# Streaming encoder trunk: the input stage's copies and roundings change engines, and 44 table steps go to GpSimd

## The chip, the cores and the metric

One core of one Trainium2 chip runs the kernel. The metric is the device time of one execution in microseconds (us).

## The reference, cut to what matters

One layer of a streaming encoder for 1024 new frames and 64 later frames (1088 rows of 1024 channels), all in fp32:

```python
h = rmsnorm(x, norm_mix_g)          # x * rsqrt(mean(x*x) + eps) * g
z = h @ w_in                        # (1088, 1024) @ (1024, 5640): pooling, SSM, q, k, v, forget, gates
lam_bar = exp(lam * dt)             # per group and state; its powers stand in a table
x = x + (sum_b sigmoid(gate_b) * (mixer_b(z) @ w_branch_b)) @ w_out
x = x + (silu(conv(h2 @ w_up)_gate) * conv(...)_val) @ w_down ;  y = rmsnorm(x, g_final)
```

The change touches the very beginning, where x is read, turned and multiplied by the first columns of w_in, and one step of the SSM table.

## The kernel before

Rows of x are channels on the partitions after turning: eight blocks of 128 channels (KD = 8) by 1088 tokens (T). A product in fp32 is made of three passes (`three_pass`): each operand is split into a rounded high part (fp32r) and a low part, and TensorE adds high*high, high*low (x), low*high. With 8 blocks a group of columns is 24 matmuls. The tokens are cut in three column groups (GROUPS: 364, 364, 360), one PSUM bank each. PSUM has eight banks: `tr` is banks 0 and 1, `acc[0]` banks 2 to 4, `acc[1]` banks 5 to 7.

The entry stage (`entry_engines`) runs over JOBS (q0 to q3, k0, f, k1, ...), each of which but "f" and "m" takes one weight tile of 128 columns (TILES). `group(i, t, g)` is 24 matmuls of job i, weight tile t and column group g. GpSimd prepares the weight tiles: multiply by the gain (L1221), wait until the tile two before has been used (tile_mm), round (L1225), low part (L1227, w_split). VectorE scales a finished job's banks into z (`scaled`, L1520, semaphore evac).

The input is turned ahead of and among the first job's groups. For each of nine blocks of tokens (TOK: eight of 128, one of 64): SP loads it (L1089, four buffers), TensorE makes eight transposes into one of two pairs of banks, `by_k[j % 2]` (L1244: tr, or acc[1]'s first two), ScalarE squares it with a sum for the norm (L1376), and copies the banks to xr (L1378, x_out). VectorE rounds xr to hh (L1481, x_hi) and forms hl = xr - hh (L1483, x_lo). From block 2 on, TensorE waits for x_out of the block two before. ScalarE's queue issues the loads of the first two weight tiles (L1370), SP's those of the later ones (L1093). TensorE's order: turns 0 to 4, group (0,0,0) once x_lo is 3, turns 5 to 8, group (0,0,1), the broadcast of the inverse norms (ones times a diagonal, L1285, into acc[1]), group (0,0,2), then job 1. ScalarE copies the broadcast to inv_b (L1386, inv_done), on which job 1 waits since it uses the same banks. Job 1 is followed by small transposes (L1339).

A second piece of work runs on VectorE between the jobs' steps, in an order written out by hand (`slot(i)` and calls of `tables`): the SSM tables, 128x32 values a step, each waiting for the one before. `vector_square(dve, 4)` stands ahead of slot(5) and squares the unit vector (c1, s1) four times, eleven steps each. Its result is used by `vector_turns(dve, (1, 2))` behind slot(5). slot(5) scales job f and copies k0's turned frames (L1536, tok_out), on which TensorE's turning of k0's last frames (L1261) waits.

Of the kernel before, what the change touches and what calls it, by code (L numbers as in the profile page):

```python
# [21 lines left out]
KD = D // P  # L22
# [218 lines left out]
class SsmTables:  # L241


    def __init__(self, carve, sem, lam_ps, cx_ps, cy_ps):
# [13 lines left out]
        self.steps_done = 0  # L258
# [123 lines left out]
    def vector_factors(self, dve):  # L382
# [24 lines left out]
        self.tt(dve, fi[:], fi[:], den[:], ALU.mult)  # L407

# [5 lines left out]
    def vector_square(self, dve, times):  # L414
        lre, lim, dt, fr, fi, den, ea, turn, c1, s1, t1, t2, t3 = self.small
        for _ in range(times):
            self.tt(dve, t1[:], c1[:], c1[:], ALU.mult)
            self.tt(dve, t2[:], s1[:], s1[:], ALU.mult)
            self.tt(dve, t3[:], c1[:], s1[:], ALU.mult)
            self.tt(dve, c1[:], t1[:], t2[:], ALU.subtract)  # L420
            self.ts(dve, s1[:], t3[:], 2.0, ALU.mult)
            self.renorm(dve, c1[:], s1[:])
# [4 lines left out]
    def vector_turns(self, dve, ns):  # L427
        rc, rs = self.turns()
        c1, s1 = self.small[8], self.small[9]
        if 1 in ns:  # L430
            self.step(dve, dve.memset(rc[:, :, 0:1], 1.0))
            self.step(dve, dve.memset(rs[:, :, 0:1], 0.0))
            self.step(dve, dve.tensor_copy(rc[:, :, 1], c1[:]))
            self.step(dve, dve.tensor_copy(rs[:, :, 1], s1[:]))
# [539 lines left out]
def entry_engines(nc, m, io, sem, entry):  # L974


    with ExitStack() as ctx:
# [27 lines left out]
        with ExitStack() as shared:  # L1005
# [55 lines left out]
                acc[1][:, 0:2].rearrange("p b (k c) -> p (b k) c", c=P)]  # L1061
        vecs = [
# [22 lines left out]
        def sync(sp):  # L1085
# [8 lines left out]

            for j in range(4):
                load_x(j)
            for j in range(4, 9):
                sp.wait_ge(x_turned, j - 3)
                sp.wait_ge(sq_done, j - 3)
                load_x(j)  # L1100
# [107 lines left out]
        def gpsimd(pool):  # L1208
# [9 lines left out]
            for t in range(len(TILES)):  # L1218
                a = t % 2
                pool.wait_ge(w_ld[a], 16 * (t // 2) + 16)  # L1220
                pool.tensor_tensor(m.raw[:, a], m.raw[:, a], gain, ALU.mult).then_inc(w_scaled, 1)  # L1221
                if t >= 2:
# [10 lines left out]
        def tensor(pe):  # L1233
# [4 lines left out]
            def turn_x(j):  # L1238
                c0, cn = TOK[j]
                pe.wait_ge(x_ld[j % 4], 16 * (j // 4) + 16)  # L1240
                if j >= 2:
                    pe.wait_ge(x_out, j - 1)
# [4 lines left out]
            def group(i, t, g):  # L1247
                a, b = i % 2, t % 2
                return three_pass(pe, acc[a][:, g, 0:GROUPS[g][1]], (lambda k: m.wh[:, b, k], lambda k: m.wl[:, b, k]),
                                  (lambda k: m.hh[:, k], lambda k: m.hl[:, k]), GROUPS[g])  # L1250
# [22 lines left out]
            for j in range(5):  # L1273
# [3 lines left out]
            group(0, 0, 0)  # L1277
            for j in range(5, 9):
                turn_x(j)
            pe.wait_ge(x_lo, 6)  # L1280
            group(0, 0, 1)
            pe.wait_ge(diag_done, 9)
            pe.wait_ge(x_out, 8)
            for g, (c0, cn) in enumerate(GROUPS):
                mm = pe.matmul(acc[1][:, g, 0:cn], m.ones[:], diag[:, c0:c0 + cn], start=True, stop=True)  # L1285
            mm.then_inc(bc_done, 1)
            pe.wait_ge(x_lo, 9)
            group(0, 0, 2).then_inc(tile_mm, 1)

            for i, job in enumerate(JOBS):  # L1290
# [6 lines left out]
                else:  # L1297
                    pe.wait_ge(inv_done, 3)
                if kind == "f":
# [67 lines left out]
        def scalar(act):  # L1367
            act.dma_start(grow[:], io["norm_mix_g"][0].rearrange("(k p) -> k p", p=P)).then_inc(g_ld, 16)
            for t in range(2):
                act.dma_start(m.raw[:, t], columns(t)).then_inc(w_ld[t], 16)  # L1370
            act.wait_ge(const, 5)
            for j, (c0, cn) in enumerate(TOK):
                act.wait_ge(x_ld[j % 4], 16 * (j // 4) + 16)
                if j:
                    act.wait_ge(sq_done, j)
                act.activation(junk[0:cn], xtok[0:cn, j % 4], ACT.Square, accum_out=ss[0:cn, j:j + 1]).then_inc(sq_done, 1)  # L1376
                act.wait_ge(x_turned, j + 1)
                act.activation(xr[:, :, c0:c0 + cn], by_k[j % 2][:, :, 0:cn], ACT.Copy).then_inc(x_out, 1)  # L1378
# [6 lines left out]
            for g, (c0, cn) in enumerate(GROUPS):  # L1385
                act.activation(m.inv_b[:, c0:c0 + cn], acc[1][:, g, 0:cn], ACT.Copy).then_inc(inv_done, 1)  # L1386
# [80 lines left out]
        def vector(dve):  # L1467
# [9 lines left out]
            dve.tensor_copy(m.gain1[:], acc[0][:, 0, 0:KD]).then_inc(g_out, 1)  # L1477
            for j, (c0, cn) in enumerate(TOK):
                x, hi = xr[:, :, c0:c0 + cn], m.hh[:, :, c0:c0 + cn]
                dve.wait_ge(x_out, j + 1)  # L1480
                dve.tensor_copy(hi, x).then_inc(x_hi, 1)  # L1481
                dve.wait_ge(x_hi, j + 1)
# [1531 lines left out]
```

## Time and profile before

| what | value |
|---|---|
| median of 3 runs | 1903.46 us (1899.62, 1903.46, 1903.72) |
| the profiled execution | 1899.79 us, its span 1898.00 us |
| mean granted TensorE clock | 0.993 |
| TensorE busy | 1854.0 us (98%) |
| VectorE, GpSimd, ScalarE busy | 1193.7 (63%), 807.0 (43%), 433.0 us (23%) |

Times in the rows are microseconds from the start of the span. In a row in order of time stand: start, length, engine, line, operation, output<-input, shape, count, and in brackets the idle time of the engine before it and what ended it. PE is TensorE, DVE VectorE, ACT ScalarE, POOL GpSimd, SPq SyncE's queue. A row can merge several instructions (xN). The granted clock is a share of 2.4 GHz. A matmul's recorded length is about twice its pitch, since two are in flight.

### The profile page before, as it was taken

To read this page: it belongs to the slowest core of one execution; us is meant where nothing else is said; L and a number is where in the kernel's file an instruction comes from. 1 tells how busy PE (TensorE), PEld (TensorE's weight loads), DVE (VectorE), ACT (ScalarE), POOL (GpSimd) and SP (SyncE) were. 2 spreads that over 40 slices of the span, in tenths; PEclk is the share of its full clock that TensorE was granted. 3 is DMA by queue.
4 is the path that set the end of the run, shared out by engine and by line. 5 is a ranking of instruction groups with operands and counts; after the bars stand their busy time and mean duration, and the time that the engine had idled before them with its cause. 6 is when DMAs were issued, how large, how long until landed. Compare 5 with 4: busy or idle time off the path is not lost. (4 is left out here: it accounts for less than half of the span.)

```text
span 1898.0 us, 28823 instructions
## 1 busy us (share of the span) xinstructions
PE 1854.0 (98%) x11323; PEld 1804.3 (95%) x11323; DVE 1193.7 (63%) x1820; ACT 433.0 (23%) x812; POOL 807.0 (43%) x461
## 2 busy tenths in 40 slices
PE   7999999999999999999999999999999999999997
PEld 6989999999989898999999999999999999999997
DVE  6788653888875545542673667557557557557556
ACT  4210123556641111140010231111111111111113
POOL 4434444333356446322232454625625625625520
PEclk8999999999999999999999999999999999999999
DMA  8634829676625454356441111101101101101102
GB/s 271 186 126 129 264 106 261 159 189 172 173 83 144 116 118 100 68 219 229 137 163 45 35 54 56 56 22 55 55 22 55 55 22 55 52 26 55 45 23 97
DMA packets 221950, 203.97 MB, mean 107 GB/s; under 512 B 58306, under 2 KB 200622, under 8 KB 221155
## 3 DMA queue, kind: packets, MB, share of 16 engines
q1 hardware_dynamic: 205650, 170.46, 31.6%
q10 hardware_dynamic: 16208, 32.25, 4.8%
q8 instruction: 62, 1.02, 0.2%
q14 instruction: 30, 0.24, 0.0%
HBM read 138.44 MB, written 59.77 MB: 104 GB/s over the span
## 5 line engine op out<-in xcount | busy, mean ns | idle before, releaser
L154 PE MATMUL bank<-act_hi,w_hi 128*128 128x364 f32 (+1 forms) x2544 | 849.1, 334 | 8.5 <-DVE act_lo L1483 3.7
L154 PE MATMUL bank<-act_lo,w_hi 128*128 128x364 f32 (+1 forms) x2544 | 839.1, 330 | 0.0
L154 PE MATMUL bank<-act_hi,w_lo 128*128 128x364 f32 (+1 forms) x2544 | 838.6, 330 | 0.0
L154 PEld LDWEIGHTS bank<-act_hi,w_hi 128*128 128x128 f32 x2544 | 480.5, 189 | 15.2 <-issue 9.2
L154 PEld LDWEIGHTS bank<-act_lo,w_hi 128*128 128x128 f32 x2544 | 480.3, 189 | 0.8
L154 PEld LDWEIGHTS bank<-act_hi,w_lo 128*128 128x128 f32 x2544 | 480.0, 189 | 0.0
L2769 DVE SCALAR_TENSOR_TENSOR conv<-up_raw,cw,conv 128x1090 f32<-128x1090 f32 x86 | 179.9, 2092 | 63.8 <-ACT up_raw L2655 33.5
L2452 POOL CAST w_hi<-w_raw 128x1024 fp32r<-128x1024 f32 x44 | 47.5, 1079 | 356.9 <-PE bank L154 351.8
L154 PE MATMUL bank<-ffn_hi,down_hi 128*128 128x364 f32 (+1 forms) x528 | 174.0, 330 | 0.7 <-DVE up_raw L2803 0.5
L154 PE MATMUL bank<-ffn_lo,down_hi 128*128 128x364 f32 (+1 forms) x528 | 173.0, 328 | 0.0
L154 PE MATMUL bank<-ffn_hi,down_lo 128*128 128x364 f32 (+1 forms) x528 | 172.7, 327 | 0.0
L2792 DVE TENSOR_TENSOR xt<-bank,xt 128x364 f32<-128x364 f32 (+1 forms) x240 | 113.4, 527 | 76.9 <-PE bank L154 76.3
L2761 DVE TENSOR_TENSOR up_raw<-bank,n_inv 128x364 f32<-128x364 f32 x129 | 58.0, 505 | 139.8 <-PE bank L154 139.6
L953 POOL CAST w_hi<-w_raw 128x1024 fp32r<-128x1024 f32 x36 | 46.0, 1278 | 201.2 <-PE bank L154 200.3
L2443 POOL TENSOR_TENSOR w_raw<-w_raw,vec 128x1024 f32<-128x1024 f32 x44 | 116.0, 2635 | 17.1 <-PE bank L154 13.0
L2454 POOL TENSOR_TENSOR w_lo<-w_raw,w_hi 128x1024 fp32r<-128x1024 f32 x44 | 109.4, 2487 | 3.5
L154 PEld LDWEIGHTS bank<-ffn_hi,down_hi 128*128 128x128 f32 x528 | 99.1, 188 | 1.4 <-DVE up_raw L2803 0.8
L154 PEld LDWEIGHTS bank<-ffn_lo,down_hi 128*128 128x128 f32 x528 | 99.4, 188 | 0.0
L154 PEld LDWEIGHTS bank<-ffn_hi,down_lo 128*128 128x128 f32 x528 | 99.0, 188 | 0.0
L2660 ACT ACTIVATE last<-up_raw 128x2 f32 (+1 forms) x86 | 13.4, 204 | 360.3 <-DVE up_raw L2762 355.5
L955 POOL TENSOR_TENSOR w_lo<-w_raw,w_hi 128x1024 fp32r<-128x1024 f32 x36 | 92.9, 2580 | 2.9
L1225 POOL CAST w_hi<-w_raw 128x1024 fp32r<-128x1024 f32 x20 | 24.7, 1236 | 147.8 <-PE bank L154 147.7
(302 smaller groups left out, 2462.6 us busy)
## 6 DMA issues: line engine op xcount, KB each, us to landing
w_raw<-in_w_up SPq DMA_DIRECT2D x44, 512.0 KB, 3.8
w_raw<-in_w_in SPq DMA_DIRECT2D x42, 512.0 KB, 4.8
gate<-gate_scratch ACTq DMA_DIRECT2D x24, 544.0 KB, 3.8
w_raw<-in_w_down SPq DMA_DIRECT2D x22, 512.0 KB, 3.3
gate_scratch<-gate_out ACTq DMA_DIRECT2D x48, 182.0 KB, 2.7
w_raw<-in_w_branch SPq DMA_DIRECT2D x12, 512.0 KB, 3.9
kh<-kh_scratch SPq DMA_DIRECT2D x16, 336.0 KB, 7.4
kl<-kl_scratch SPq DMA_DIRECT2D x16, 336.0 KB, 8.2
```

Source lines behind the costliest of these rows:

```text
L154: mm = pe.matmul(out, w(k), x(k)[:, c0:c0 + cn], start=first and k == ks[0] and n == 0, stop=last and k == ks[-1] and n == 2)
L953: pool.tensor_copy(m.wh[:, a], m.raw[:, a]).then_inc(s.w_hi, 1)
L955: pool.tensor_tensor(m.wl[:, a], m.raw[:, a], m.wh[:, a].bitcast(F32), ALU.subtract).then_inc(s.w_split, 1)
L1225: pool.tensor_copy(m.wh[:, a], m.raw[:, a]).then_inc(w_hi, 1)
L2443: pool.tensor_tensor(m.raw[:, a], m.raw[:, a], by_channel(m.vec[:, 8:16]), ALU.mult).then_inc(*pool_did.mark(f"sc_{blk}"))
L2452: pool.tensor_copy(hi[:, a], m.raw[:, a]).then_inc(*pool_did.mark(f"hi_{blk}"))
L2454: pool.tensor_tensor(lo[:, a], m.raw[:, a], hi[:, a].bitcast(F32), ALU.subtract).then_inc(*pool_did.mark(f"lo_{blk}"))
L2660: ins = act.activation(by_tile(last[:, n], 2)[:, bass.ds(f, 1)], up[:, a, c0:c0 + 2].unsqueeze(1), ACT.Copy)
L2761: dve.tensor_tensor(up[:, a, HP + c0:HP + c0 + n], acc[a][:, g, 0:n], inv[:, c0:c0 + n], ALU.mult)
L2769: dve.scalar_tensor_tensor(out=cv[:, a], in0=up[:, a, t:UP - 2 + t], scalar=m.cw01[:, bass.ds(f + 44 * t, 1)], in1=cv[:, a], op0=ALU.mult, ...
L2792: ins = dve.tensor_tensor(m.xt[:, d, c0:c0 + cn], acc[d % 2][:, g, 0:cn], m.xt[:, d, c0:c0 + cn], ALU.add)
```

## The change

VectorE, no longer ScalarE, copies the turned block from PSUM to xr; ScalarE rounds xr to hh; VectorE forms hl directly out of PSUM, minus hh, one block behind its copy. TensorE waits for x_lo, no longer x_out, before it uses a pair of banks again. SP loads the first weight tile ahead of x and the second behind four blocks of x; ScalarE's queue no longer loads weights. A small Square at the start brings ScalarE's table load forward. Group (0,0,0) is cut in four quarters that stand between turns 3 to 7; two groups of job 1 stand ahead of the broadcast, which goes to three other banks (`spread`), and the third stands behind group (0,0,2). `pool_square` does the 44 squaring steps on GpSimd in two halves, behind the gain multiply of weight tiles 6 and 7, with its temporaries in c_rows; VectorE waits for all 44 (square_step) at the head of `vector_turns`. The diff, cut:

```diff
@@ -255,7 +255,7 @@
         self.act_did = Steps(sem("tab_act_did"), ["exp_dt", "exp_re", "exp_chunk", "sin"])
-        self.steps_done = 0
+        self.steps_done, self.squares_done, self.square_step = 0, 0, sem("tab_square")
 
@@ -405,21 +405,38 @@
         self.tt(dve, fi[:], fi[:], den[:], ALU.mult)
+        dve.sem_inc(self.re_dt_ready, 1)
 
...
 
-    def vector_square(self, dve, times):
-        lre, lim, dt, fr, fi, den, ea, turn, c1, s1, t1, t2, t3 = self.small
+    def pool_square(self, pool, times):
+
+        c1, s1 = self.small[8][:], self.small[9][:]
+        t1, t2, t3 = (self.c_rows[:, 0, 0, n * G32:(n + 1) * G32] for n in range(3))
+        if self.squares_done == 0:
+            pool.wait_ge(self.re_dt_ready, 2)
+
+        def done(ins, wait=True):
+            ins.then_inc(self.square_step, 1)
+            self.squares_done += 1
+            if wait:
+                pool.wait_ge(self.square_step, self.squares_done)
+
         for _ in range(times):
-            self.tt(dve, t1[:], c1[:], c1[:], ALU.mult)
-            self.tt(dve, t2[:], s1[:], s1[:], ALU.mult)
-            self.tt(dve, t3[:], c1[:], s1[:], ALU.mult)
-            self.tt(dve, c1[:], t1[:], t2[:], ALU.subtract)
-            self.ts(dve, s1[:], t3[:], 2.0, ALU.mult)
-            self.renorm(dve, c1[:], s1[:])
+            done(pool.tensor_tensor(t1, c1, c1, ALU.mult), False)
+            done(pool.tensor_tensor(t2, s1, s1, ALU.mult), False)
+            done(pool.tensor_tensor(t3, c1, s1, ALU.mult))
+            done(pool.tensor_tensor(c1, t1, t2, ALU.subtract), False)
+            done(pool.tensor_scalar(s1, t3, 2.0, None, ALU.mult))
+            done(pool.tensor_tensor(t1, c1, c1, ALU.mult), False)
+            done(pool.tensor_tensor(t2, s1, s1, ALU.mult))
+            done(pool.tensor_tensor(t1, t1, t2, ALU.add))
+            done(pool.tensor_scalar(t1, t1, -0.5, 1.5, ALU.mult, ALU.add))
+            done(pool.tensor_tensor(c1, c1, t1, ALU.mult), False)
+            done(pool.tensor_tensor(s1, s1, t1, ALU.mult))
 
@@ -428,6 +445,7 @@
         if 1 in ns:
+            dve.wait_ge(self.square_step, 44)
             self.step(dve, dve.memset(rc[:, :, 0:1], 1.0))
@@ -1059,6 +1077,7 @@
                 acc[1][:, 0:2].rearrange("p b (k c) -> p (b k) c", c=P)]
+        spread = [tr[:, 0], tr[:, 1], acc[1][:, 2]]
         vecs = [
@@ -1092,8 +1111,10 @@
 
+            sp.dma_start(m.raw[:, 0], columns(0)).then_inc(w_ld[0], 16)
             for j in range(4):
                 load_x(j)
+            sp.dma_start(m.raw[:, 1], columns(1)).then_inc(w_ld[1], 16)
             for j in range(4, 9):
@@ -1219,6 +1240,8 @@
                 pool.tensor_tensor(m.raw[:, a], m.raw[:, a], gain, ALU.mult).then_inc(w_scaled, 1)
+                if t in (6, 7):
+                    tables.pool_square(pool, 2)
                 if t >= 2:
@@ -1239,15 +1262,16 @@
                 if j >= 2:
-                    pe.wait_ge(x_out, j - 1)
+                    pe.wait_ge(x_lo, j - 1)
                 for k in range(KD):
                     mm = pe.transpose(by_k[j % 2][:, k, 0:cn], xtok[0:cn, j % 4, k * P:(k + 1) * P], m.ident[0:cn, 0:cn])
                 mm.then_inc(x_turned, 1)
 
-            def group(i, t, g):
+            def group(i, t, g, ks=range(KD)):
                 a, b = i % 2, t % 2
                 return three_pass(pe, acc[a][:, g, 0:GROUPS[g][1]], (lambda k: m.wh[:, b, k], lambda k: m.wl[:, b, k]),
-                                  (lambda k: m.hh[:, k], lambda k: m.hl[:, k]), GROUPS[g])
+                                  (lambda k: m.hh[:, k], lambda k: m.hl[:, k]), GROUPS[g], first=ks[0] == 0,
+                                  last=ks[-1] == KD - 1, ks=ks)
 
@@ -1270,22 +1294,28 @@
 
-            for j in range(5):
+            for j in range(4):
                 turn_x(j)
             pe.wait_ge(w_split, 1)
             pe.wait_ge(x_lo, 3)
-            group(0, 0, 0)
-            for j in range(5, 9):
-                turn_x(j)
+            for q in range(4):
+                group(0, 0, 0, range(2 * q, 2 * q + 2))
+                turn_x(4 + q)
+            turn_x(8)
             pe.wait_ge(x_lo, 6)
             group(0, 0, 1)
+            pe.wait_ge(w_split, 2)
+            pe.wait_ge(x_lo, 8)
+            group(1, 1, 0)
+            group(1, 1, 1)
+            pe.wait_ge(x_lo, 9)
             pe.wait_ge(diag_done, 9)
-            pe.wait_ge(x_out, 8)
             for g, (c0, cn) in enumerate(GROUPS):
-                mm = pe.matmul(acc[1][:, g, 0:cn], m.ones[:], diag[:, c0:c0 + cn], start=True, stop=True)
+                mm = pe.matmul(spread[g][:, 0:cn], m.ones[:], diag[:, c0:c0 + cn], start=True, stop=True)
             mm.then_inc(bc_done, 1)
-            pe.wait_ge(x_lo, 9)
             group(0, 0, 2).then_inc(tile_mm, 1)
+            pe.wait_ge(inv_done, 3)
+            group(1, 1, 2).then_inc(tile_mm, 1)
 
@@ -1294,9 +1324,9 @@
                     pe.wait_ge(evac, i - 1)
-                else:
-                    pe.wait_ge(inv_done, 3)
-                if kind == "f":
+                if i == 1:
+                    pass
+                elif kind == "f":
                     pe.wait_ge(wf_lo, 1)
@@ -1366,16 +1396,14 @@
             act.dma_start(grow[:], io["norm_mix_g"][0].rearrange("(k p) -> k p", p=P)).then_inc(g_ld, 16)
-            for t in range(2):
-                act.dma_start(m.raw[:, t], columns(t)).then_inc(w_ld[t], 16)
             act.wait_ge(const, 5)
+            act.activation(junk[:, 0:1], m.eps[:], ACT.Square).then_inc(const, 1)
             for j, (c0, cn) in enumerate(TOK):
                 act.wait_ge(x_ld[j % 4], 16 * (j // 4) + 16)
-                if j:
-                    act.wait_ge(sq_done, j)
+                act.wait_ge(*((sq_done, j) if j else (const, 6)))
                 act.activation(junk[0:cn], xtok[0:cn, j % 4], ACT.Square, accum_out=ss[0:cn, j:j + 1]).then_inc(sq_done, 1)
-                act.wait_ge(x_turned, j + 1)
-                act.activation(xr[:, :, c0:c0 + cn], by_k[j % 2][:, :, 0:cn], ACT.Copy).then_inc(x_out, 1)
+                act.wait_ge(x_out, j + 1)
+                act.activation(m.hh[:, :, c0:c0 + cn], xr[:, :, c0:c0 + cn], ACT.Copy).then_inc(x_hi, 1)
             act.wait_ge(sq_done, 9)
@@ -1383,7 +1411,7 @@
             for g, (c0, cn) in enumerate(GROUPS):
-                act.activation(m.inv_b[:, c0:c0 + cn], acc[1][:, g, 0:cn], ACT.Copy).then_inc(inv_done, 1)
+                act.activation(m.inv_b[:, c0:c0 + cn], spread[g][:, 0:cn], ACT.Copy).then_inc(inv_done, 1)
 
@@ -1475,12 +1503,18 @@
             dve.tensor_copy(m.gain1[:], acc[0][:, 0, 0:KD]).then_inc(g_out, 1)
+            def x_low(j):
+                c0, cn = TOK[j]
+                dve.wait_ge(x_hi, j + 1)
+                dve.tensor_tensor(m.hl[:, :, c0:c0 + cn], by_k[j % 2][:, :, 0:cn], m.hh[:, :, c0:c0 + cn].bitcast(F32),
+                                  ALU.subtract).then_inc(x_lo, 1)
+
             for j, (c0, cn) in enumerate(TOK):
-                x, hi = xr[:, :, c0:c0 + cn], m.hh[:, :, c0:c0 + cn]
-                dve.wait_ge(x_out, j + 1)
-                dve.tensor_copy(hi, x).then_inc(x_hi, 1)
-                dve.wait_ge(x_hi, j + 1)
-                dve.tensor_tensor(m.hl[:, :, c0:c0 + cn], x, hi.bitcast(F32), ALU.subtract).then_inc(x_lo, 1)
+                dve.wait_ge(x_turned, j + 1)
+                dve.tensor_copy(xr[:, :, c0:c0 + cn], by_k[j % 2][:, :, 0:cn]).then_inc(x_out, 1)
+                if j:
+                    x_low(j - 1)
+            x_low(8)
             dve.wait_ge(root_done, 1)
@@ -1623,7 +1657,6 @@
             dve.tensor_scalar(clfn, tr[0:HEADS, 1, 0:PAST], -1.0, None, ALU.mult).then_inc(hist_out, 1)
-            tables.vector_square(dve, 4)
             slot(5)
```

## Rows read from the trace of the kernel before

**Rows 1.** The page, busy time of each engine, share of the span.

```profile
PE 1854.0 (98%) x11323; PEld 1804.3 (95%) x11323; DVE 1193.7 (63%) x1820; ACT 433.0 (23%) x812; POOL 807.0 (43%) x461
```

**Rows 2.** Stretches: start:end, length, busy by engine, granted clock, DMA share, GB/s.

```profile
4.60:11.20 6.60, 6.42 (x32) 5.70 (x32) 3.12 (x4) 6.57 (x10) 0.82 (x1) 1.00 1.09 360
11.20:18.36 7.16, 1.97 (x8) 1.59 (x9) 7.13 (x4) 5.72 (x9) 7.01 (x4) 0.63 0.85 319
18.36:24.70 6.34, 6.34 (x24) 6.33 (x25) 6.31 (x3) 0.00 (x0) 6.20 (x4) 0.61 0.39 100
30.04:36.00 5.96, 5.80 (x24) 5.50 (x24) 5.82 (x13) 3.76 (x6) 0.00 (x0) 0.71 0.74 169
43.00:55.00 12.00, 12.00 (x75) 11.88 (x73) 1.48 (x4) 0.00 (x0) 5.27 (x4) 1.00 0.89 195
```

**Rows 3.** TensorE: a group by form (4.5 to 9.7), then order of time.

```profile
L1244 PE MATMUL bank<-ident,room_region 128*128 128x128 f32 x24 | 5.4, 418 | 1.8 <-DMA room_region<-in_x_prompt 1.8
4.60 6.54 PE L1244 MATMUL bank<-ident,room_region 128*128 128x128 f32 x32 [1.82 <-DMA room_region<-in_x_prompt]
13.15 1.97 PE L1244 MATMUL bank<-ident,room_region 128*128 128x128 f32 x8 [2.02 <-DMA room_region<-in_x_prompt]
26.95 1.06 PE L1244 MATMUL bank<-ident,room_region 128*128 128x128 f32 x8 [0.33 <-ACT tab_region L1378]
28.90 0.68 PE L1244 MATMUL bank<-ident,room_region 64*128 64x64 f32 x8 [0.89 <-ACT tab_region L1378]
36.81 2.10 PE L1285 MATMUL bank<-z,ones 128*128 128x364 f32 x6 [0.97 <-DVE z L1488]
42.68 0.33 PE L154 MATMUL bank<-act_hi,w_hi 128*128 128x364 f32 x1
54.71 0.73 PE L1339 MATMUL bank<-ident,half_region 80*128 80x80 f32 x4
```

**Rows 4.** VectorE: a group by form (0 to 60), then order of time.

```profile
L1483 DVE TENSOR_TENSOR act_lo<-tab_region,act_hi 128x1024 fp32r<-128x1024 f32 x8 | 15.7, 1961 | 0.3
28.76 1.23 DVE L1483 TENSOR_TENSOR act_lo<-tab_region,act_hi 128x1024 fp32r<-128x1024 f32 x1
34.08 0.69 DVE L1483 TENSOR_TENSOR act_lo<-tab_region,act_hi 128x512 fp32r<-128x512 f32 x1
```

**Rows 5.** ScalarE in order of time.

```profile
27.75 1.01 ACT L1378 ACTIVATE tab_region<-bank 128x1024 f32<-128x1024 f32 x1
```

**Rows 6.** VectorE's reads of PSUM by line (min/median/max), then both engines in time.

```profile
L1614 DVE TENSOR_TENSOR room_region<-bank,room_region x2: 674/676/678, 85.5 to 86.1; 128x512 fp32r<-128x512 f32 x2
86.72 1.72 DVE L1618 TENSOR_TENSOR room_region<-room_region 128x1024 fp32r<-128x1024 f32 x1
84.40 2.96 POOL L1221 TENSOR_TENSOR w_raw<-w_raw,gain 128x1024 f32<-128x1024 f32 x1
```

**Rows 7.** SyncE's queue in order of time: start, time of issue.

```profile
17.16 0.40 SPq L1093 DMA_DIRECT2D w_raw<-in_w_in  x1
```

**Rows 8.** GpSimd in order of time, weight tile 2.

```profile
44.04 2.39 POOL L1227 TENSOR_TENSOR w_lo<-w_raw,w_hi 128x1024 fp32r<-128x1024 f32 x1
```

**Rows 9.** VectorE and TensorE in order of time, 99 to 122.

```profile
99.07 2.10 DVE L317 TENSOR_TENSOR tab_region<-tab_region 128x32 f32<-128x32 f32 x4
106.08 1.03 PE L1261 MATMUL bank<-ident,z 128*128 128x128 f32 x8
112.24 0.30 PE L1261 MATMUL bank<-ident,z 128*64 128x128 f32 x1 [1.09 <-DVE tok_region L1536]
114.77 0.09 DVE L431 MEMSET tab_region<- 128x32 f32 x1
120.51 1.42 DVE L1520 SCALAR_TENSOR_TENSOR z<-bank,inv_b 128x364 f32<-128x364 f32 x3 [1.01 <-PE bank L154]
```

**Rows 10.** GpSimd's smallest groups with two inputs, by form, whole span.

```profile
L643 POOL TENSOR_TENSOR nck<-nck,mask 128x128 f32<-128x128 f32 x64 | 30.0, 471 | 125.9 <-DVE row_stats L868 121.7 <-DMA nck<-nc_scratch 4.1
L646 POOL TENSOR_TENSOR nck<-nck,mask 64x64 f32<-64x64 f32 x8 | 2.8, 351 | 0.0
```

## The prediction

> **What bounds the kernel now.** Read the page's busy shares first: TensorE is busy 98% of the span (its weight loads 95%), VectorE 63%, ScalarE and GpSimd less [rows 1]. So only what moves TensorE counts, and a microsecond saved or lost ahead of its dense stretch comes out at the end. Next the table by stretches of the first 55 us [rows 2]: idle and slow time lie ahead of 43 us; from there TensorE works 12.00 of 12.00 us. Last the order of time [rows 3]: x is turned from 4.60 to 29.58 (28.90 + 0.68), the first weight tile's three groups run among and behind it, the second tile's three from 42.68, and the next work starts at 54.71. That is the mark I compare. What sets the pace ahead of it is VectorE: its low step for a tile takes 1.23 us alone, but 1.96 in the mean of eight [rows 4], since GpSimd prepares weights beside it.
>
> **What the change does to the order.** Before, turn j waited for ScalarE's copy of tile j-2 alone. Now it waits for VectorE's low part of tile j-2 (x_lo at j-1), which reads the same banks. VectorE's order is copy(j-1), low(j-2), copy(j), low(j-1), and copy(j) waits for turn j. So a loop closes: low(j-2), turn(j), copy(j), low(j-1), turn(j+1). The two bank pairs no longer let TensorE turn in VectorE's shadow: VectorE stands idle during a turn with both its next steps queued behind the wait, and TensorE during a copy and a low, but for the quarter of a group put there. Everything that TensorE does up to the mark is queued behind these waits.
>
> **Prices of the loop.** No row shows 1024 columns from PSUM on VectorE. For 512 columns a subtract from a bank takes 0.67 us [rows 6]; the next 512 cost 0.54 where both inputs are in SBUF (1.23 for 1024, 0.69 for 512 [rows 4]). That is 1.2 us, 1.13 to the start of the next, so copy and low take 2.34. Bounds of one: 1.07 (0.54 twice) and 1.34 (0.67 twice). A turn takes 1.06 us in a stretch with the granted clock at its upper level, 1.97 at 13.15, at the lower one [rows 2, 3]. Two handovers of 0.12 (ScalarE ended a copy at 28.76, the turn began at 28.90 [rows 3, 5]) make 0.24. Period: 3.6 us at 2.4 GHz, 4.5 at 1.2 GHz.
>
> **When the loop starts.** Weight tile 0 now goes ahead of x tile 0 on SP's queue. x0 landed at 4.60. It is issued 0.4 us later (an issue of a weight tile takes 0.40 [rows 7]), and up to 512 KB lie ahead of it, 1.4 us at the 360 GB/s of 4.6 to 11.2 [rows 2]; but weights from ScalarE's queue shared the DMA engines before too. So its landing L is between 4.6 and 6.4; I take 5.2, nearer to the row. Turns 0 and 1 took some 0.23 us a matmul (24 matmuls took 5.4 us with the wait of 1.8 left out, as 8 took 1.97 at 13.15 [rows 3]), so turn 0 ends at L+2.0, turn 1 at L+3.9, copy 1 at L+5.2, low 0 at L+6.4; its rounded part is there by L+4.3 (1.01 us on ScalarE [rows 5]). Turn 2 starts at L+6.5 = 11.7.
>
> **The sum of the input stage.** Turns 2 to 7 are six periods; turn 8, half as wide, is 0.7 or 1.1 us. The first quarter group waits for x_lo 3 as turn 4 does and stands ahead of it, so it lies on the loop: 1.0 us at the upper clock (a quarter of a group's 4.0), 1.8 at the lower (a quarter of the 6.34 at a mean of 0.61 [rows 2], and some more). The other three quarters run beside copy and low, 2.34 us; without that cover each would cost as much. Upper clock throughout: 21.6 + 0.7 + 1.0 = 23.3; lower: 27.0 + 1.1 + 1.8 = 29.9. The clock was low after each stretch in which TensorE had waited (0.63, 0.61, 0.71 [rows 2]) and rose inside unbroken groups; the loop is neither, so I take the middle, 26.6. Turn 8 ends at 38.3, against 29.58.
>
> Behind it five groups and the broadcast follow without a wait: a group takes 4.0 us (42.68 to 54.71 is three), the broadcast with a group 5.87 (36.81 to 42.68) [rows 3]: 21.9 in all, and 0.9 for a low clock at its start, half of what the second group lost so (5.80 for 4.0 [rows 2]). What is late next there: tile 8's low part, 2 us after turn 8, needed 12 us after it; the diagonal behind it, likewise; and weight tile 2, whose rounding and low part wait for the first tile's end and then took 3.6 us (to 46.43, after 42.85 [rows 3, 8]), under the 4.0 of the group that is left. If this thin cover goes, it costs up to 1 us. Tiles 0 and 1 are split long before. SP issues weight tile 2 and the small tables behind x8, some 7 us later than at 17.16 [rows 7], and the cache loads likewise; their users move by 6 us too.
>
> Mark: 38.3 + 21.9 + 0.9 = 61.1, against 54.71: **+6.4 us**. Bounds: L = 4.6 and the upper clock, 4.6 + 6.5 + 23.3 + 21.9 = 56.3, +1.6; L = 6.4 and the lower one, 6.4 + 6.5 + 29.9 + 21.9 + 1.8 = 66.5, +11.8. The copies that leave ScalarE, VectorE's casts and the collisions with GpSimd that go are inside this sum.
>
> Beside GpSimd's multiply at 84.40 the bank subtracts took 0.67 us, the SBUF one behind them 1.72 for 1.23 [rows 4, 6]. By the Trainium skill (SBUF — State Buffer, "Who interferes with whom") a VectorE instruction with at most one SBUF input, outside the two-port modes, does not contend with GpSimd. By this rule, the trace agrees, the sum stands; were the new steps held like the old ones, three tiles would each add some 0.7 us.
>
> **The table steps.** On VectorE the 44 steps began at 99.07, the first held until GpSimd's multiply ended, and went on to 110.1; for the frames copy behind them TensorE sat idle 1.09 us at 112.24, having ended its turns at 107.1 [rows 9]. Without them the copy is done near 109, under the group that ran to 111.15: **-1.1**. Late next is VectorE's turn tables, from 114.77, 4.4 us long, ahead of the evacuation at 120.51 [rows 9]; they now wait for GpSimd. No row shows a 128x32 step on GpSimd: 128x128 takes 0.47 us, 64x64 0.35 [rows 10]; on their line 32 columns take 0.29. Ends: 0.22 (VectorE's) and 0.47. With 12 waits of 0.1 a half of 22 takes 7.6 us (6.0 to 11.5). It starts when tile 6's multiply ends, 87.4 [rows 6], and ends at 95.0, so that tile's cast is a good 1 us late and its split done near 99, needed at 120; SP's load of tile 8, and the stores queued behind its wait, slip as much, with nothing of TensorE's behind them. Tile 7's multiply ends at 101.6, the second half at 109.2; VectorE comes to it at 111 and can start as late as 115. Beside the power tables (88 to 94) each engine can hold the other up; TensorE next needs VectorE at 106. If these covers go, it is rival D.
>
> **Result.** +6.4 - 1.1 = +5.3 (bounds +0.5 and +10.7). The profiled execution took 1899.79 us (span 1898.00, 1.79 around it): 1905.1. The median of the three runs, 1903.46, lies 3.7 above it; the runs stand at either value (1899.62, 1903.46, 1903.72), and by the median it is 1908.8. I take the middle: **1906.9**.
>
> **Rivals.**
> A. Faster: the loop doesn't bind and the period is VectorE's 2.34 us. For it: TensorE's turn of 1.06 us fits in that shadow. Against: x_lo at j-1. Turn 8 would end at 11.7 + 14.0 + 1.7 = 27.4, the mark be near 50: -6, so 1893 to 1898. It decides at a period of 2.8 us: above it less than 3.8 us are gained. Chance 0.08.
> B. TensorE holds the upper clock in the loop, as in its later turns (1.06 us [rows 3]): +0.5 to +2, 1900 to 1905. Against: the levels of rows 2. Chance 0.12.
> C. It stays at the lower clock throughout. For it: turn 4 and the group behind it ran so. +8 to +10.7: 1908 to 1914. Chance 0.12. The Trainium skill says (TensorE: Matmul & The Clock Gate, Part 1) that the throttled rate is the default and activity releases it; by that alone this would be the likelier one.
> D. The table steps stay on the path: GpSimd needs over 0.48 us a step with its wait (44 steps in the 21 us that are left of 87.4 to 115 beside a split and a multiply), VectorE waits in its turn tables, and the evacuations and frame copies behind it hold TensorE. At 0.6 a step VectorE is 5 us late, of which up to 5 pass on: 1906 to 1913. Against: rows 10. Chance 0.04. The Trainium skill (GPSIMD Engine Reference, 3. Performance versus the Vector engine) has GpSimd at about twice VectorE's time for two inputs; with VectorE's 0.22 that is an estimate of 0.45, just under the point.
> E. Both parts cancel or do nothing: 1900 to 1905. Chance 0.02.
>
> **How the numbers follow.** The forecast (1903 to 1911) has 0.62. The range 1899.5 to 1913 leaves out A and some tails. Less than about 0.2% (3.8 us: outside 1899.7 to 1907.3) can't be told from no change. Slower: half of the forecast's case with C and D, 0.47. Same: the other half with B and E, 0.45. Faster: 0.08.
>
> **What would show it.** In the order of time of the changed kernel: turns 3 to 8 at a pitch of 3.6 to 4.5 us, each begun within 0.15 us of a low part's end, VectorE idle 1 to 2 us ahead of each copy; turn 8 ending near 38; no gap on TensorE from there to the mark near 61. The wait at 112 gone, GpSimd's steps near 0.3 us, no wait of the turn tables for them. A pitch under 2.8 us would prove the direction wrong, turn 8 ending before 34 its size.

## The result, and the profile after

| | before | after |
|---|---|---|
| median | 1900.01 us (7 runs, 1897.98 to 1903.72) | 1909.13 us (7 runs, 1906.47 to 1911.23) |
| the profiled execution's span | 1898.0 us | 1905.3 us |
| TensorE busy | 1854.0 us | 1853.9 us |
| start of the small transposes behind job 1 (the mark) | 54.71 us | 61.70 us |

The ratio is 1.0041, with a 95% interval of 1.0029 to 1.0052: the change makes the kernel some 7.8 us slower (5.5 to 9.9); the two medians lie 9.1 us apart. TensorE's work is the same to 0.1 us; what grew is its idle time. The waits of TensorE in the first 200 us, of the kernel after (who waited, for whom, us in total, times, longest):

```profile
PE bank L1267 <- DVE act_lo L1509: 12.2, 6, 2.5
PE bank L1267 <- DMA room_region<-in_x_prompt: 3.5, 1, 3.5
PE bank L154 <- DVE act_lo L1509: 2.5, 1, 2.5
PE bank L1259 <- DMA gain_rows<-in_norm_mix_g: 2.4, 1, 2.4
PE bank L1285 <- DVE tok_region L1570: 0.4, 1, 0.4
```

The first line is a wait that the kernel before didn't have: a turn (L1267) waits for a low part, each time but for the first two and turn 4 (where the first quarter group takes the wait, third line). Before, no turn waited longer than 0.9 us for an engine [rows 3]. TensorE of the kernel after in order of time, the answers to [rows 3]:

```profile
6.16 3.68 PE L1267 MATMUL bank<-ident,room_region 128*128 128x128 f32 x16 [3.53 <-DMA room_region<-in_x_prompt]
12.37 1.07 PE L1267 MATMUL bank<-ident,room_region 128*128 128x128 f32 x8 [2.54 <-DVE act_lo L1509]
15.98 1.94 PE L1267 MATMUL bank<-ident,room_region 128*128 128x128 f32 x8 [2.54 <-DVE act_lo L1509]
22.42 1.88 PE L1267 MATMUL bank<-ident,room_region 128*128 128x128 f32 x8
26.84 1.06 PE L1267 MATMUL bank<-ident,room_region 128*128 128x128 f32 x8 [1.54 <-DVE act_lo L1509]
30.44 1.06 PE L1267 MATMUL bank<-ident,room_region 128*128 128x128 f32 x8 [1.53 <-DVE act_lo L1509]
34.05 1.06 PE L1267 MATMUL bank<-ident,room_region 128*128 128x128 f32 x8 [1.54 <-DVE act_lo L1509]
37.65 0.98 PE L1267 MATMUL bank<-ident,room_region 64*128 64x64 f32 x8 [2.54 <-DVE act_lo L1509]
51.88 1.99 PE L1314 MATMUL bank<-z,ones 128*128 128x364 f32 x6
61.70 0.72 PE L1369 MATMUL bank<-ident,half_region 80*128 80x80 f32 x4
```

And VectorE of the kernel after, one round of the loop and the next copy (L1514 copies, L1509 forms the low part):

```profile
25.48 1.21 DVE L1509 TENSOR_TENSOR act_lo<-bank,act_hi 128x1024 fp32r<-128x1024 f32 x1
27.94 1.23 DVE L1514 COPY tab_region<-bank 128x1024 f32<-128x1024 f32 x1 [1.25 <-PE bank L1267]
29.08 1.21 DVE L1509 TENSOR_TENSOR act_lo<-bank,act_hi 128x1024 fp32r<-128x1024 f32 x1
31.55 1.22 DVE L1514 COPY tab_region<-bank 128x1024 f32<-128x1024 f32 x1 [1.25 <-PE bank L1267]
```

Read the two fences together: a low part ends at 26.69, turn 5 starts at 26.84 and ends at 27.90, the copy starts at 27.94, the next low part ends at 30.29, turn 6 starts at 30.44. The period is 3.60 us. VectorE's 1.25 us of idle time is the turn, TensorE's 1.54 is what copy and low leave beside a quarter group. The granted clock, the answers to [rows 2] (columns as there):

```profile
11.00:18.00 7.00, 3.01 (x16) 2.43 (x16) 3.62 (x5) 4.60 (x8) 5.30 (x3) 0.71 0.69 219
18.00:26.00 8.00, 4.84 (x20) 4.50 (x20) 3.98 (x4) 2.50 (x4) 0.00 (x0) 0.62 0.26 75
26.00:38.00 12.00, 5.55 (x40) 4.83 (x41) 7.76 (x7) 7.48 (x11) 1.90 (x1) 0.99 0.65 151
37.50:43.00 5.50, 5.35 (x27) 5.26 (x28) 3.71 (x11) 3.22 (x5) 0.00 (x0) 0.69 0.91 225
```

Both levels occur, as forecast: the lower one (1.2 GHz) from 14 to 24 us, the upper one (2.4 GHz) to some 37 us, and the lower one again for some 3.4 us from turn 8 on.

### The profile page after: what moved, and what is told of

It is laid out like the page before. It is cut to its first block and busy times, and to the rows that moved or that the text cites. A ratio compares the mean times of both kernels' runs of the same rounds, so it can differ in the third digit from the quotient of the medians.

```text
span 1905.3 us, 28824 instructions
## 1 busy us (share of the span) xinstructions
PE 1853.9 (97%) x11323; PEld 1804.2 (95%) x11323; DVE 1180.3 (62%) x1776; ACT 434.4 (23%) x813; POOL 815.3 (43%) x505
## 5 line engine op out<-in xcount | busy, mean ns | idle before, releaser
L2485 POOL CAST w_hi<-w_raw 128x1024 fp32r<-128x1024 f32 x44 | 47.5, 1080 | 356.7 <-PE bank L154 351.6
L971 POOL CAST w_hi<-w_raw 128x1024 fp32r<-128x1024 f32 x36 | 45.7, 1269 | 201.6 <-PE bank L154 200.7
L661 POOL TENSOR_TENSOR nck<-nck,mask 128x128 f32<-128x128 f32 x64 | 30.3, 476 | 127.1 <-DVE row_stats L886 123.1
```

What stands on the lines that cost most here:

```text
L661: pool.tensor_tensor(keys, keys, mask[:], ALU.add).then_inc(masked, 1)
L971: pool.tensor_copy(m.wh[:, a], m.raw[:, a]).then_inc(s.w_hi, 1)
L2485: pool.tensor_copy(hi[:, a], m.raw[:, a]).then_inc(*pool_did.mark(f"hi_{blk}"))
```

## The experiments

Theory: the input stage is a loop of low part, turn, copy, since the low part reads the banks, and it alone costs the 7 us ahead of the mark; the table steps give 1.1 us back. Each ratio below is to runs of the kernel before that were made beside the runs in question; their medians lay between 1900.01 and 1902.02 us, so kernels are compared by ratio and not by median. Rivals: VectorE's doubled time per block (two steps of 1.2 us) is the cost, whatever the order; the later x0 is; or the table steps cost time elsewhere.

### The table steps alone, and the input part alone

The first kernel is the one before with `pool_square` and its wait, the second the one after with `vector_square` back:

```diff
-            tables.vector_square(dve, 4)
...
+                if t in (6, 7):
+                    tables.pool_square(pool, 2)
```

> The kernel before with the table steps alone moved to GpSimd. Theory: they stood on the path for 1.1 us. The wait of 1.09 us at 112.24 goes, the mark (the start of the small transposes behind job 1) stays at 54.7, the time falls by 1.1 us (ratio to before 0.9994, hardly to be told from 1). Rival (the steps cost TensorE nothing, another engine is late next): the wait stays or another of its size appears in 107 to 150. Rival (GpSimd makes VectorE late): a wait of the turn tables on GpSimd and 1 us or more added in 115 to 150.

> The changed kernel with the table steps back on VectorE; only the input part differs from before. Theory: the input part carries the whole loss. The mark is at 61.7 (+7.0), the wait of 1.1 us is back (now near 119), the time is before + 7 to 9 us (ratio 1.004 to 1.005), about 1 us above the changed kernel. Rival (table steps on GpSimd cost time somewhere): this kernel is faster than the changed one.

Measured: table steps alone 1899.53 us median, ratio to before 0.9991 (0.9981 to 1.0001), which can't be told from 1; input part alone 1909.23 us, ratio 1.0041 (1.0025 to 1.0057), the changed kernel's own. So the input part carries the loss. Its mark came at 62.95 and not at the expected 61.7: its granted clock was 0.56 from 38 to 44 us, at the start of the dense stretch, against 0.73 in the changed kernel. Nor do the ratios show the 1 us that was expected between these two. The medians don't resolve the steps' gain; the traces do. From the kernel with the input part alone, where the wait is back:

```profile
120.90 0.30 PE L1265 MATMUL bank<-ident,z 128*64 128x128 f32 x1 [1.52 <-DVE tok_region L1550]
```

and in the table of landmarks below the time from the mark to the attention stage is 256.4 to 256.9 us in all three kernels with the steps on VectorE, and 254.8 to 255.1 in all eight with the steps on GpSimd. The gain is 1.4 us between the kernel before and the one with the table steps alone, 1.8 us between the one with the input part alone and the changed kernel, and nothing is lost elsewhere up to there.

### Opening the loop in two ways

The low part from the copy in SBUF, so that a turn waits for the copy alone:

```diff
-                    pe.wait_ge(x_lo, j - 1)
+                    pe.wait_ge(x_out, j - 1)
...
-                dve.tensor_tensor(m.hl[:, :, c0:c0 + cn], by_k[j % 2][:, :, 0:cn], m.hh[...].bitcast(F32),
+                dve.tensor_tensor(m.hl[:, :, c0:c0 + cn], xr[:, :, c0:c0 + cn], m.hh[...].bitcast(F32),
```

> The changed kernel, but VectorE forms the low part from the copy in SBUF, so TensorE waits for the copy alone (x_out) before it uses a pair of banks again; the same VectorE instructions of 1.2 us in the same order. Loop theory: without the loop VectorE runs through at about 2.4 us a block, turn 8 ends at 28 to 31 instead of 38.6, the mark comes at 50 to 53, the time is 9 to 11 us under the changed kernel, 2 to 4 under before (ratio 0.998 to 0.999). Rival (VectorE's 2.4 us for each block, twice what one of its steps took alone, is what costs): pitch and mark stay as in the changed kernel within 1 us, as VectorE's instructions are as many and as long. Rival (the late x0 and the clock cost it): the mark falls by less than 3 us.

A third pair of banks, with the low part still out of PSUM:

```diff
-        by_k = [tr[:].rearrange("p b (k c) -> p (b k) c", c=P),
+        by_k = [acc[0][:, 1:3].rearrange("p b (k c) -> p (b k) c", c=P),
+                tr[:].rearrange("p b (k c) -> p (b k) c", c=P),
                 acc[1][:, 0:2].rearrange("p b (k c) -> p (b k) c", c=P)]
...
-                if j >= 2:
-                    pe.wait_ge(x_lo, j - 1)
+                if j >= 3:
+                    pe.wait_ge(x_lo, j - 2)
...
```

The part left out takes `by_k[j % 3]` and moves the waits ahead of groups (0,0,1) and (1,1,0) from x_lo 6 and 8 to 7 and 9, since those groups write banks that blocks 6 and 8 now use.

> The changed kernel with a third pair of banks for turning (banks 3 and 4 of acc[0], idle then), low part still out of PSUM; turn j waits for the low part of block j-3. Loop theory: the same gain as with the low part from SBUF: VectorE without idle time ahead of its copies but at the first quarter group, pitch 2.3 to 2.5 us, turn 8 ends at 28 to 31, mark at 49.5 to 53, ratio to before 0.997 to 0.999. Rival (reads of PSUM as such, or VectorE's rate): within 1 us of the changed kernel.

Measured: 1898.50 us, ratio to before 0.9989 (0.9978 to 1.0000), mark at 53.99; and 1898.63 us, ratio 0.9989 (0.9978 to 0.9999), mark at 53.62. With VectorE's steps as many and at least as long, 7.7 and 8.1 us of the mark are gone, and some 10 us of the time. That refutes the rival of VectorE's doubled time. In the first of the two kernels some low parts are even longer, as they now read SBUF alone, beside GpSimd's work:

```profile
16.24 3.36 DVE L1509 TENSOR_TENSOR act_lo<-tab_region,act_hi 128x1024 fp32r<-128x1024 f32 x1
```

VectorE of the kernel with three pairs, in order of time:

```profile
15.85 1.22 DVE L1510 TENSOR_TENSOR act_lo<-bank,act_hi 128x1024 fp32r<-128x1024 f32 x1
20.93 1.23 DVE L1515 COPY tab_region<-bank 128x1024 f32<-128x1024 f32 x1 [3.86 <-PE bank L1268]
22.07 1.22 DVE L1510 TENSOR_TENSOR act_lo<-bank,act_hi 128x1024 fp32r<-128x1024 f32 x1
23.20 1.22 DVE L1515 COPY tab_region<-bank 128x1024 f32<-128x1024 f32 x1
24.33 1.22 DVE L1510 TENSOR_TENSOR act_lo<-bank,act_hi 128x1024 fp32r<-128x1024 f32 x1
```

The pitch is 2.27 us. Behind copy 1 one idle time is left, 3.86 us ahead of copy 4: turn 4 stands behind the first quarter group, which waits for the low part of block 2. Both marks came 0.6 to 1 us later than the upper end of what I had expected. This idle time is the likely reason, but these two kernels don't show it by themselves; the version with three pairs and later quarters, below, has no such idle time and its mark at 49.9.

### The order of the first loads

```diff
-            sp.dma_start(m.raw[:, 0], columns(0)).then_inc(w_ld[0], 16)
-            for j in range(4):
+            load_x(0)
+            sp.dma_start(m.raw[:, 0], columns(0)).then_inc(w_ld[0], 16)
+            for j in range(1, 4):
                 load_x(j)
```

> The changed kernel with x block 0 issued ahead of weight tile 0 on SP's queue (blocks 1 to 3 behind it). Theory: the order of these loads cost 1.5 us (x0 turned from 6.16 instead of 4.60), all on the loop. The first turn starts at 4.6 to 4.9, the mark is at 60.1 to 60.8, the time 1 to 1.6 us under the changed kernel. Rival (the loop and the quarter groups alone; the late x0 is made up for by them): the mark stays at 61.7. Rival (weight tile 0, now later, holds the first group): a wait of the first group on GpSimd instead.

Measured: 1907.86 us, ratio to before 1.0030 (1.0019 to 1.0041), which overlaps with the changed kernel's; mark at 63.83, later and not earlier. My expectation missed. TensorE of this kernel, first turns:

```profile
4.94 1.97 PE L1268 MATMUL bank<-ident,room_region 128*128 128x128 f32 x8 [2.41 <-DMA room_region<-in_x_prompt]
7.94 1.97 PE L1268 MATMUL bank<-ident,room_region 128*128 128x128 f32 x8 [1.03 <-DMA room_region<-in_x_prompt]
12.45 1.94 PE L1268 MATMUL bank<-ident,room_region 128*128 128x128 f32 x8 [2.54 <-DVE act_lo L1510]
```

x0 is turned 1.2 us earlier, but x1 now stands behind the weights and is turned from 7.94; the copy of block 1, which starts the loop, begins at 9.94 (9.87 in the changed kernel), and turn 2 at 12.45 (12.37). The loop starts with block 1, and the weight tile lies ahead of x1 in both orders, so moving it behind x0 alone moves nothing; an order with the tile behind x1 wasn't tried, and it may still be what holds x1 back. The rest of the mark's delay lies in TensorE's pace: 0.6 us from turn 2 to turn 8, 1.5 us behind it. From 38 to 44 us the granted clock was 0.51. In the first turns of the loop the lengths show the slow pace (turn 2 took 1.94 us against 1.07), but the granted clock recorded for 12 to 38 us is 1.00, so here the lengths and the record disagree:

```profile
12.00:38.00 26.00, 13.63 (x72) 11.78 (x72) 14.26 (x13) 12.70 (x19) 7.24 (x5) 1.00 0.46 132
38.00:44.00 6.00, 5.68 (x23) 5.59 (x24) 4.12 (x12) 3.39 (x6) 0.00 (x0) 0.51 0.96 243
```

### The first quarter group off the loop

```diff
-            for j in range(4):
+            for j in range(5):
                 turn_x(j)
...
             for q in range(4):
                 group(0, 0, 0, range(2 * q, 2 * q + 2))
-                turn_x(4 + q)
-            turn_x(8)
+                turn_x(5 + q)
```

> The changed kernel with each quarter group one turn later (the first behind turn 4, not ahead of it). Theory: the first quarter stood on the loop, 1.0 us at the upper clock and 1.8 to 2.0 at the lower one. VectorE's idle time ahead of copy 4 falls from 4.0 to 2.1 us, turn 8 ends at 36.6 to 37.6, the mark is 1.0 to 2.0 us earlier, near 60. Rival (quarters cost nothing, TensorE is idle anyway): mark at 61.7. Rival (less work at that place keeps the clock low for longer): mark the same or later, with a lower granted clock in 24 to 38.

Measured: 1906.10 us, ratio to before 1.0020 (1.0011 to 1.0030). VectorE's idle time ahead of copy 4, in this kernel and in the changed one:

```profile
24.16 1.23 DVE L1513 COPY tab_region<-bank 128x1024 f32<-128x1024 f32 x1 [2.12 <-PE bank L1267]
24.34 1.23 DVE L1514 COPY tab_region<-bank 128x1024 f32<-128x1024 f32 x1 [4.02 <-PE bank L1267]
```

So the quarter stood on the loop with 1.9 us. The mark, 61.58, hardly shows it, for two reasons that the trace has: x0 happened to land at 7.01, 0.85 us later than there, and turn 2, 1.07 us there, took 1.94, the length of a turn at the lower clock (though the granted clock recorded here is 1.00 until turn 8). From the start of turn 2 to that of turn 8 it is 24.26 us instead of 25.28. That the quarter costs is shown; how much of it reaches the time is between these 1.0 us and the 4 us between the two ratios, whose intervals touch.

### The groups of job 1 ahead of the broadcast, alone

The kernel before with this part of the change (the lines of it are in the diff ahead, from `pe.wait_ge(w_split, 2)` to `group(1, 1, 2)`, with `spread`).

> The kernel before with one part of the change alone: two groups of job 1 ahead of the broadcast, which goes to the banks of spread, and the third behind group (0,0,2). Theory: what this part can give is the wait ahead of the broadcast, 0.97 us: the mark moves from 54.7 to 53.7, the time by 1 us (ratio to before 0.9995). Rival (it gives most of what VectorE's and ScalarE's exchange costs elsewhere, 3 us and more): mark under 52. Rival (the third weight tile, with less time between the first tile's last group and its use, comes late): a wait of TensorE at job 2 and no gain.

Measured: 1899.04 us, ratio to before 0.9986 (0.9976 to 0.9996). The mark is at 53.42, 1.3 us earlier, with no wait of TensorE from 31 us to it; job 2 doesn't wait for its weights either. This part of the change is good by itself. The mark moved by about the 0.97 us wait that it covers; the time fell by 2.7 us (0.8 to 4.6), which is more than the mark shows.

### A version that beats both

Three pairs, the quarters one turn later and x0 first:

```diff
-                    pe.wait_ge(x_lo, j - 1)
+                    pe.wait_ge(x_lo, j - 2)
...
-            for j in range(4):
+            for j in range(5):
                 turn_x(j)
...
```

> A version meant to beat both kernels: the changed kernel with three pairs of banks for turning, x block 0 ahead of the weights and each quarter group one turn later. Loop theory: VectorE goes through the nine blocks without idle time ahead of its copies, the low part of block 8 is done near 27 (32.4 with three pairs alone), turn 8 ends near 24 to 26, the mark comes at 48 to 51 and the time is 5 to 7 us under before (ratio 0.9965 to 0.9975). Rival (TensorE's own work at the lower clock is now the bound): VectorE idle ahead of its copies again, mark at 52 to 54, no gain over three pairs alone.

Measured: 1894.63 us (5 runs, 1893.87 to 1895.55), ratio to before 0.9960 (0.9946 to 0.9973); mark at 49.91. VectorE has no idle time ahead of copies 2 to 8:

```profile
12.56 1.21 DVE L1515 COPY tab_region<-bank 128x1024 f32<-128x1024 f32 x1
13.69 1.21 DVE L1510 TENSOR_TENSOR act_lo<-bank,act_hi 128x1024 fp32r<-128x1024 f32 x1
14.83 1.21 DVE L1515 COPY tab_region<-bank 128x1024 f32<-128x1024 f32 x1
15.96 1.21 DVE L1510 TENSOR_TENSOR act_lo<-bank,act_hi 128x1024 fp32r<-128x1024 f32 x1
...
26.86 1.81 DVE L1510 TENSOR_TENSOR act_lo<-bank,act_hi 128x1024 fp32r<-128x1024 f32 x2
```

The last low part is done at 28.67 (41.09 in the changed kernel, 34.77 before).

The same version with the engines' exchange undone, to see whether that is worth having:

```diff
-                act.wait_ge(x_out, j + 1)
-                act.activation(m.hh[:, :, c0:c0 + cn], xr[:, :, c0:c0 + cn], ACT.Copy).then_inc(x_hi, 1)
+                act.wait_ge(x_turned, j + 1)
+                act.activation(xr[:, :, c0:c0 + cn], by_k[j % 3][:, :, 0:cn], ACT.Copy).then_inc(x_out, 1)
...
-                dve.tensor_copy(xr[:, :, c0:c0 + cn], by_k[j % 3][:, :, 0:cn]).then_inc(x_out, 1)
-                if j:
-                    x_low(j - 1)
+                dve.tensor_copy(hi, x).then_inc(x_hi, 1)
+                dve.wait_ge(x_hi, j + 1)
+                dve.tensor_tensor(m.hl[:, :, c0:c0 + cn], x, hi.bitcast(F32), ALU.subtract).then_inc(x_lo, 1)
```

> The version with three pairs, later quarters and x block 0 first, but with the engines' exchange undone: ScalarE copies from PSUM, VectorE rounds and subtracts in SBUF, as before the change. Theory: the exchange is worth having once the loop is open, since a VectorE step out of PSUM is not held by GpSimd: here the steps beside GpSimd's two splits (6.8 to 18.2) take 2 to 3.3 us each again, the low part of block 8 is done at 31 to 32 (28.7 with the exchange), the mark is at 51 to 53 against 49.9, the time 1 to 3 us above that version. Rival (the exchange gives nothing, all of the gain is order and banks): mark at 49.2 to 50.6, since VectorE's 1.9 us a block alone are less than the 2.3 of two steps with PSUM.

Measured: 1896.40 us, ratio to before 0.9980 (0.9971 to 0.9988), mark at 53.45, 3.5 us behind. VectorE and GpSimd of this kernel:

```profile
10.69 2.82 DVE L1510 CAST act_hi<-tab_region 128x1024 fp32r<-128x1024 f32 x1
13.55 2.80 DVE L1512 TENSOR_TENSOR act_lo<-tab_region,act_hi 128x1024 fp32r<-128x1024 f32 x1
16.27 1.52 DVE L1510 CAST act_hi<-tab_region 128x1024 fp32r<-128x1024 f32 x1
17.82 3.25 DVE L1512 TENSOR_TENSOR act_lo<-tab_region,act_hi 128x1024 fp32r<-128x1024 f32 x1
20.99 0.68 DVE L1510 CAST act_hi<-tab_region 128x1024 fp32r<-128x1024 f32 x1
```

```profile
9.75 3.22 POOL L1252 TENSOR_TENSOR w_lo<-w_raw,w_hi 128x1024 fp32r<-128x1024 f32 x1
12.93 2.34 POOL L1244 TENSOR_TENSOR w_raw<-w_raw,gain 128x1024 f32<-128x1024 f32 x1
15.33 1.91 POOL L1250 CAST w_hi<-w_raw 128x1024 fp32r<-128x1024 f32 x1
17.32 2.66 POOL L1252 TENSOR_TENSOR w_lo<-w_raw,w_hi 128x1024 fp32r<-128x1024 f32 x1
```

Beside GpSimd's steps, until 19.98, VectorE's last 1.5 to 3.3 us, and behind them 0.68 again; the rounding at 22.85, beside GpSimd's next multiply, takes 2.38. With reads of PSUM they stay at 1.2. By the mark the exchange itself is good and what it lacked was banks; by the time it is worth 0.2%, with two intervals that just touch (0.9946 to 0.9973, 0.9971 to 0.9988).

### Where the rest of the time went

Four spans of every profiled execution (us): to the mark, from there to the first row of the attention stage on VectorE, to that stage's last, and the rest.

| kernel | mark | to attention | attention | rest |
|---|---|---|---|---|
| before | 54.7 | 256.4 | 245.3 | 1341.6 |
| after | 61.7 | 255.0 | 247.0 | 1341.6 |
| table steps alone | 54.9 | 255.0 | 244.0 | 1342.6 |
| input part alone | 63.0 | 256.9 | 246.0 | 1342.9 |
| low part from SBUF | 54.0 | 255.1 | 244.1 | 1340.7 |
| three pairs | 53.6 | 255.0 | 245.7 | 1342.6 |
| x0 first | 63.8 | 255.1 | 247.7 | 1342.7 |
| quarters later | 61.6 | 255.1 | 244.4 | 1342.6 |
| groups ahead alone | 53.4 | 256.6 | 245.5 | 1341.9 |
| best version | 49.9 | 255.0 | 244.1 | 1344.5 |
| exchange undone | 53.5 | 254.8 | 244.3 | 1340.9 |

The profiles of before and after differ by 7.3 us: +7.0 to the mark, -1.3 to the attention stage (before rounding), +1.7 in it. That stage has the same instructions in all kernels and takes 244.0 to 247.7 us. In the profile of before the clock dipped once around 350 us, in that of after twice (0.83 in 330 to 340, 0.93 and 0.90 in 350 to 370). Multiply the length of each 10 us stretch of the stage by what its granted clock lacks to 1, and add up: 2.0 us before, 3.6 us after. The difference of 1.6 is the stage's own 1.7. In ten of the eleven kernels the stage takes 243.4 to 244.4 us beyond this sum; the one with x0 first takes 246.0. So the 1.7 us are the clock's.

Whether the change brings the dips about isn't settled by one profile of each kernel. Three of the four kernels with the loop have the longest stages (246.0, 247.0, 247.7), but the fourth has 244.4 and no dip, and two kernels without the loop have sums of 1.7, as the one with the input part alone (1.8). These last two columns scatter by 3.7 and 3.8 us; one kernel's runs lie 2 to 10 us apart.

## Why the prediction was right, and where it missed

The forecast was slower by 5.3 us, at 1906.9 us in a range of 1899.5 to 1913.0; measured were 1909.13 and a ratio that makes 7.8 us. Point by point:

- **The loop.** Right, and shown by the two ways of opening it. The period was forecast at 3.6 us at the upper clock and 4.5 at the lower, and is 3.60 and 4.48 (turn 3 to the first quarter group); a copy or low part at 1.2 us, it is 1.21 to 1.23; a turn starts 0.15 us behind a low part.
- **The start of the loop.** Mis-sized by 0.7 us: turn 2 started at 12.37, not 11.7. x0 was turned from 6.16, not 5.2. The place of x0 among the loads does explain its landing (4.94 with x0 first), but not the start of the loop, as I had it: with x0 first the loop starts no earlier, since block 1 then waits. The first quarter group, too, was a term of this sum, 1.0 to 1.8 us; it measured 1.9.
- **The clock.** The mix of both levels was right in sum (25.3 us from turn 2 to turn 8, where half and half gave 25.7 without turn 8). The reason given, that the clock falls where TensorE waits, didn't hold: from 26 to 38 us it was at 0.99 with TensorE busy for 5.55 of 12 us. Rival B's mechanism held for four of the six periods (turns 2, 5, 6 and 7), rival C's for turns 3 and 4, some 10 of the 25 us. Nor are the first turns explained: turns 0 and 1 took 3.68 us for 16 matmuls, the slow pace, under a recorded granted clock of 1.00.
- **Turn 8 and the mark.** Forecast 38.3 and 61.1, measured 38.63 and 61.70. Some of this nearness is luck: the loop started 0.7 us late and took 0.3 us less than its term. Behind turn 8 it took 23.1 us, forecast 22.8; no gap, and the thin cover of weight tile 2 held: its low part ended at 61.46, the 4.0 us of the last group were enough.
- **The table steps.** -1.1 forecast, -1.4 and -1.8 measured in the two pairs of kernels. GpSimd's steps took 0.22 to 0.46 us but for the first of them (1.21), most of them 0.24 to 0.27 (forecast 0.29); a half took 8.1 and 6.0 us (7.6). The three rows below are the first step of the first half, beside VectorE's work, and the first and last of the second half. VectorE's turn tables began at 117.85, 2.8 us after the last step, and waited for nothing, so rival D didn't come.

```profile
94.51 1.21 POOL L429 TENSOR_TENSOR tab_region<-tab_region 128x32 f32<-128x32 f32 x1
...
109.10 0.24 POOL L429 TENSOR_TENSOR tab_region<-tab_region 128x32 f32<-128x32 f32 x1
...
114.80 0.26 POOL L439 TENSOR_TENSOR tab_region<-tab_region 128x32 f32<-128x32 f32 x1
```

- **The time.** By the steps above the change costs 7.0 - 1.3 = 5.7 us where 5.3 was forecast. The other 2.1 us of the measured 7.8 aren't assigned to a step; the profiled pair has 1.7 us of clock dips in the attention stage, but whether the runs as a whole have them is open, and the interval (5.5 to 9.9 us) just takes in the 5.7. Taking the middle between the profiled execution and the median of three put the base at 1901.6; the median of seven lay at 1900.01, by the profiled one. So the base was 1.6 us too high and the change's cost too low, and these two errors offset each other in the 1906.9: part of its nearness to 1909.13 is luck.
- **Rival A.** It didn't come, and its price was too high: with the loop opened and nothing else changed the mark was at 54.0 and 53.6, not near 50. Only the version with later quarters and x0 first got there.
- **The chances.** Slower had 0.47 and same 0.45. The bounds of +0.5 to +10.7 were wide because the clock was left open; the middle of them was a good guess, not a derived number.
- **Contention.** By the Trainium skill (SBUF — State Buffer, "Who interferes with whom") a VectorE instruction with at most one SBUF input, outside the two-port modes, doesn't contend with GpSimd. The trace agrees: beside GpSimd's split the low parts out of PSUM took 1.21 us, those out of SBUF 2.80 and 3.25, and 3.36 in the changed kernel with nothing but the low part's source and the wait exchanged.

## What to carry to other kernels

When a consumer is made to read a buffer a second time, the buffer's release moves behind that read; count the buffers again, since with two of them an order of copy(j), low(j-1) turns overlap into a loop of all three steps. Look for an idle bank before giving up the idea: with a third pair alone the change went from 0.4% slower to 0.1% faster, and with the quarters one turn later and x0 first as well to 0.4% faster. Work put into a loop's gaps can still stand on the loop: the first quarter group did, with 1.9 us, since it stood ahead of a turn.

## What the runs showed of the hardware

VectorE's steps of 1024 fp32 columns out of PSUM took 1.21 to 1.23 us in every kernel, whether GpSimd worked or not, against 0.68 to 2.87 us for a rounding and 1.22 to 3.36 us for a low part within SBUF. I had not expected the clock to stay at its upper level from 26 to 37 us with TensorE idle for more than half of that time, nor that one and the same stage of some 245 us scatters by 3.7 us between kernels, most of it with the clock's dips. The recorded granted clock doesn't always show the slow pace: in two kernels it reads 1.00 while a turn takes 1.94 us, the length that it has at 0.50. A GpSimd step of 128x32 mostly has a pitch of 0.2 to 0.35 us with its wait, near VectorE's 0.22.
